# Attention side work on 4 and 8 columns: norm variances as 128x4 with Newton steps on VectorE, softmax sums through memory to 128x8

### What is the reference?

```python
def diff_attention(q1, q2, k1, k2, v, lam):
    scale = ATTN_QK_DIM ** -0.5
    s1 = jnp.einsum('bhqd,bhkd->bhqk', q1, k1, preferred_element_type=jnp.float32) * scale
    s2 = jnp.einsum('bhqd,bhkd->bhqk', q2, k2, preferred_element_type=jnp.float32) * scale
    p = jax.nn.softmax(s1, axis=-1) - lam * jax.nn.softmax(s2, axis=-1)
    return jnp.einsum('bhqk,bhkv->bhqv', p.astype(v.dtype), v)
...
        o = rms_norm(o_attn, subln_g) * (1.0 - lam_init)
```

### Which lines change?

The event ROOT leaves ScalarE: the sums of squares come out of TensorE as 128 queries by 4 groups, and VectorE takes the inverse root with an integer estimate and three Newton steps. The softmax sums are copied out at TAKE instead of being inverted there, stored, loaded back as 128 partitions by 8 columns, inverted and scaled by lambda at a new event RCP, and then stored and spread as before. The places of the later events move by 1 or 2 steps. The very last two ROOTs of each layer (`att_root_all`) stay on ScalarE.

```diff
@@ -138,7 +139,7 @@
 LA = 2
 NE = 12
 SUM_STEPS, SUM_FROM = 4, 7
-SCALE_AT, JOIN_AT, NORM_AT, ROOT_AT, SPREAD_AT, LAST_AT = 14, 15, 24, 24, 27, 37
+RCP_AT, SCALE_AT, JOIN_AT, NORM_AT, ROOT_AT, SPREAD_AT, LAST_AT = 6, 16, 17, 25, 25, 29, 39
 TAPS_AT = (7, 8, 9, 11, 12, 13)
 EARLY = ({(0, "conv"): 2, (0, 1): 1, (0, 3): 1, (0, 5): 1, (0, "v1"): 1, (0, "v3"): 2, (0, "uf"): 4,
           (4, "c0"): 2, (4, "uf"): 2,
...
@@ -201,11 +202,11 @@
             emit(it[1])
 
     def take(tn):
-        flush(("SCALE", "JOIN"), tn - 2)
+        flush(("RCP", "SCALE", "JOIN"), tn - 2)
         out.append(("TAKE", tn))
         if tn < len(tiles) - 1:
             later = CTX_LATER if len(tiles[tn][2]) == NCB else 0
-            pend.extend([at + later, (what, tn)] for at, what in ((SCALE_AT, "SCALE"), (JOIN_AT, "JOIN"), (NORM_AT, "NORM"), (ROOT_AT, "ROOT"), (SPREAD_AT, "SPREAD"), (LAST_AT, "LAST")))
+            pend.extend([at + later, (what, tn)] for at, what in ((RCP_AT, "RCP"), (SCALE_AT, "SCALE"), (JOIN_AT, "JOIN"), (NORM_AT, "NORM"), (ROOT_AT, "ROOT"), (SPREAD_AT, "SPREAD"), (LAST_AT, "LAST")))
 
     def age():
         for it in pend:
...
@@ -909,7 +920,7 @@
                 w.wait_ge(d_sq.sem, d_sq.after(n_tile(l, tn)))
                 w.wait_ge(u.emptied, u.before)
                 for g in range(4):
-                    ins = e.matmul(u.ap[32 * g:32 * g + 32, 0:128], lhsT=ones_bf[:, 0:32], rhs=sqb[n_tile(l, tn) % 2][:, g * 128:(g + 1) * 128], start=True, stop=True, tile_position=(0, 32 * g))
+                    ins = e.matmul(u.ap[:, g:g + 1], lhsT=sqb[n_tile(l, tn) % 2][:, g:512:4], rhs=ones_bf[:, 0:1], start=True, stop=True)
                 ins.then_inc(u.filled, 1)
 
             def att_norm_all(tn, bank):
...
@@ -1325,19 +1336,6 @@
                 if ti in FT[l]:
                     evict_uf(ti)
 
-            def att_root(tn):
-                n_t = n_tile(l, tn)
-                u = ps[("ss", l, tn)]
-                w.wait_ge(u.filled, u.full)
-                if n_t:
-                    w.wait_ge(a_rs.sem, a_rs.after(n_t - 1))
-                n_s = n_spread[(l, tn)]
-                if n_s >= 2:
-                    w.wait_ge(st_rs.sem, st_rs.after(n_s - 2))
-                e.activation(out=rsc[n_s % 2], in_=u.ap[:, 0:128], func=AF.Ln, scale=1.0 / 128, bias=epsT[:, 0:1]).then_inc(u.emptied, 1)
-                w.wait_ge(u.emptied, u.after)
-                e.activation(out=rsc[n_s % 2], in_=rsc[n_s % 2], func=AF.Exp, scale=-0.5).then_inc(*a_rs.one())
-
             def att_root_all(tn):
 
                 n_t = n_tile(l, tn)
...
@@ -1743,6 +1739,29 @@
                 flat = of.rearrange("p a b -> p (a b)")
                 e.tensor_tensor(out=sqb[n_t % 2], in0=flat, in1=flat, op=ALU.mult).then_inc(*d_sq.one())
 
+            def newton_done():
+                w.wait_ge(d_newton.sem, d_newton.after(d_newton.n - 1))
+
+            def att_root(arg):
+
+                u, n_s = ps[("ss", l, arg)], n_spread[(l, arg)]
+                y = rsc[n_s % 2]
+                w.wait_ge(u.filled, u.full)
+                if n_s:
+                    newton_done()
+                e.tensor_scalar(out=var, in0=u.ap[:, 0:4], scalar1=1.0 / 128, scalar2=EPS, op0=ALU.mult, op1=ALU.add).then_inc(u.emptied, 1)
+                w.wait_ge(u.emptied, u.after)
+                if n_s >= 2:
+                    w.wait_ge(st_rs.sem, st_rs.after(n_s - 2))
+                e.tensor_scalar(out=rsc_bits[n_s % 2], in0=var_bits, scalar1=-0.5, scalar2=1597463007.0, op0=ALU.mult, op1=ALU.add).then_inc(*d_newton.one())
+                for _ in range(3):
+                    newton_done()
+                    e.tensor_tensor(out=newt, in0=y, in1=y, op=ALU.mult).then_inc(*d_newton.one())
+                    newton_done()
+                    e.scalar_tensor_tensor(out=newt, in0=newt, scalar=-0.5, in1=var, op0=ALU.mult, op1=ALU.mult).then_inc(*d_newton.one())
+                    newton_done()
+                    e.scalar_tensor_tensor(out=y, in0=newt, scalar=1.5, in1=y, op0=ALU.add, op1=ALU.mult).then_inc(*d_newton.one())
+
             def att_last(arg):
                 n_t = n_tile(l, arg)
                 p, q0, kbs = att_tiles(l)[arg]
...
@@ -1750,7 +1769,7 @@
                 if (l, arg) in n_spread:
                     w.wait_ge(ld_rs.sem, ld_rs.after(n_spread[(l, arg)]))
                 else:
-                    w.wait_ge(a_rs.sem, a_rs.after(n_t))
+                    w.wait_ge(a_rs.sem, a_rs.after(n_whole[(l, arg)]))
                 e.scalar_tensor_tensor(out=mixT[:, 2 * p:2 * p + 2, q0:q0 + 256], in0=ofs[n_t % 2], scalar=gcol[:, l:l + 1], in1=rall[:].rearrange("p (a b) -> p a b", b=256), op0=ALU.mult, op1=ALU.mult).then_inc(*d_att.one())
 
 
...
@@ -1771,15 +1790,21 @@
                     e.tensor_copy(out=Osb[n_t % 2], in_=ps.pair(4)).then_inc(o.emptied, 1)
                     w.wait_ge(t_sum.sem, t_sum.after(sum_no[step_no[(l, arg, steps - 1)]]))
                     if n_t >= 2:
-                        w.wait_ge(st_rcp.sem, st_rcp.after(n_t - 2))
-                    e.reciprocal(out=Rcs[n_t % 2], in_=lsum.ap[:, 0:256]).then_inc(lsum.emptied, 1)
-                    w.wait_ge(lsum.emptied, lsum.after)
+                        w.wait_ge(st_lsum.sem, st_lsum.after(n_t - 2))
+                    e.tensor_copy(out=Rcs[n_t % 2], in_=lsum.ap[:, 0:256]).then_inc(lsum.emptied, 1)
+                elif what == "RCP":
+                    n_t = n_tile(l, arg)
+                    w.wait_ge(ld_lsum.sem, ld_lsum.after(n_t))
+                    e.reciprocal(out=Lcs[n_t % 2], in_=Lcs[n_t % 2]).then_inc(*d_inv.one())
+                    w.wait_ge(d_inv.sem, d_inv.after(n_t))
                     w.wait_ge(d_lamcol.sem, d_lamcol.after(2 * DEPTH))
-                    e.tensor_scalar(out=Rcs[n_t % 2], in0=Rcs[n_t % 2], scalar1=lamcol[:, l:l + 1], scalar2=None, op0=ALU.mult).then_inc(*d_rcp.one())
+                    e.tensor_scalar(out=Lcs[n_t % 2], in0=Lcs[n_t % 2], scalar1=lamcol[:, l:l + 1], scalar2=None, op0=ALU.mult).then_inc(*d_rcp.one())
                 elif what == "SCALE":
                     att_scale(arg)
                 elif what == "JOIN":
                     att_join(arg)
+                elif what == "ROOT":
+                    att_root(arg)
                 elif what == "LAST":
                     att_last(arg)
 
...
@@ -2144,31 +2169,43 @@
 
             for what, arg in att_order(l):
                 if what == "ROOT":
-                    n_t, n_s = n_tile(l, arg), n_spread[(l, arg)]
-                    w.wait_ge(a_rs.sem, a_rs.after(n_t))
+                    n_s = n_spread[(l, arg)]
+                    w.wait_ge(d_newton.sem, d_newton.after(10 * (n_s + 1) - 1))
                     if n_s >= 2:
                         w.wait_ge(ld_rs.sem, ld_rs.after(n_s - 2))
-                    e.dma_start(out=rs_d[n_s % 2], in_=rsc[n_s % 2][0:128:32, :]).then_inc(*st_rs.one())
+                    e.dma_start(out=rs_d[n_s % 2], in_=rsc[n_s % 2]).then_inc(*st_rs.one())
                 elif what == "SPREAD":
                     n_t, n_s = n_tile(l, arg), n_spread[(l, arg)]
                     w.wait_ge(st_rs.sem, st_rs.after(n_s))
                     if n_t:
                         w.wait_ge(d_att.sem, d_att.after(n_t - 1))
-                    e.dma_start(out=rall[:], in_=rs_d[n_s % 2].rearrange("g q -> (g q)").partition_broadcast(128)).then_inc(*ld_rs.one())
+                    e.dma_start(out=rall[:], in_=rs_d[n_s % 2].rearrange("q g -> (q g)").partition_broadcast(128)).then_inc(*ld_rs.one())
                 if what == "S" and arg[0:2] == (ATT_T[l] // 2, LOAD_AT):
                     u = ps[("S", l, arg[0], arg[1])]
                     w.wait_ge(u.filled, u.full)
                     load_dft(0)
                 if what == "TAKE":
                     n_t = n_tile(l, arg)
+                    lsum = ps[("L", l, arg)]
+                    w.wait_ge(lsum.emptied, lsum.after)
+                    if n_t >= 2:
+                        w.wait_ge(ld_lsum.sem, ld_lsum.after(n_t - 2))
+                        w.wait_ge(st_rcp.sem, st_rcp.after(n_t - 2))
+                    e.dma_start(out=lsum_d[n_t % 2], in_=Rcs[n_t % 2][0:128:32, :]).then_inc(*st_lsum.one())
+                    w.wait_ge(st_lsum.sem, st_lsum.after(n_t))
+                    if n_t:
+                        w.wait_ge(d_inv.sem, d_inv.after(n_t - 1))
+                    e.dma_start(out=Lcs[n_t % 2], in_=lsum_d[n_t % 2].rearrange("g (a j) -> (g a) j", j=8)).then_inc(*ld_lsum.one())
+                elif what == "RCP":
+                    n_t = n_tile(l, arg)
                     w.wait_ge(d_rcp.sem, d_rcp.after(n_t))
                     if n_t >= 2:
                         w.wait_ge(ld_rcp.sem, ld_rcp.after(n_t - 2))
-                    e.dma_start(out=rcp_d[n_t % 2], in_=Rcs[n_t % 2][0:128:32, :]).then_inc(*st_rcp.one())
+                    e.dma_start(out=rcp_d[n_t % 2], in_=Lcs[n_t % 2]).then_inc(*st_rcp.one())
```

(25 more changed lines are left out.)

### Where does the old version spend its time?

How to read it: one execution, slowest core, us unless ns; L and a number is a source line. 1 busy time by engine, 2 the same in 40 slices (tenths; PEclk the granted TensorE clock), 3 DMA queues, 4 the chain that set the end, 5 groups by cost and what they waited for, 6 DMA issues and landing times.

```text
span 2174.0 us, 42347 instructions; the slowest of 8 cores (2168.2 to 2174.0 us)
## 1 busy us (share of the span) xinstructions
PE 2068.9 (95%) x15158; PEld 976.2 (45%) x15158; DVE 1334.5 (61%) x1883; ACT 1029.9 (47%) x1386; POOL 368.4 (17%) x399
## 2 busy tenths in 40 slices
PE   3999999999999999999999999999999999999996
PEld 1544444444444554545544444444444444444442
DVE  1677988878564443444458768887766444344447
ACT  2443999997662111111135229999976411111124
POOL 1224344343220000000016330000013000000001
PEclk8999999999999999999999999999999999999998
DMA  9520355435803303022054005543145042302203
GB/s 168 130 88 11 73 100 113 113 75 134 232 2 59 56 4 58 1 44 40 5 136 129 1 3 102 104 104 73 46 150 144 1 73 44 58 6 39 44 1 155
DMA packets 31642, 158.67 MB, mean 73 GB/s; under 512 B 4176, under 2 KB 6224, under 8 KB 21200
## 3 DMA queue, kind: packets, MB, share of 16 engines
q0 software_dynamic: 14224, 73.93, 19.1%
q1 hardware_dynamic: 17216, 82.03, 12.2%
HBM read 211.84 MB, written 18.03 MB: 106 GB/s over the span
## 4 chain that ended last, share of the span: by engine, by line
PE 86%; DVE 4%; DMA 3%; issue 3%; ACT 3%; POOL 1%; DVEq 0%; SPq 0%; ACTq 0%; POOLq 0%
PE ps L1115 29%; PE ps L1135 14%; PE ps L871 12%; PE ps L849 7%; PE ps L1092 5%; PE ps L750 4%; PE ps L904 3%; PE ps L766 3%; PE ps L799 2%; DMA arena<-w_in 2%; DMA arena<-xT 1%; PE ps L781 1%; DVE arena L1854 1%; ACT arena L1359 1%; DVE arena L1546 1%
## 5 line engine op out<-in xcount | busy, mean ns | idle before, releaser
L1115 PE MATMUL ps<-arena 128*128 128x512 bf16 (+1 forms) x3168 | 657.2, 368 | 5.1 <-ACT arena L1478 4.4
L1359 ACT ACTIVATE arena<-ps 128x1024 bf16<-128x1024 f32 x580 | 548.2, 1031 | 22.5 <-PE ps L849 18.0
L1115 PEld LDWEIGHTS ps<-arena 128*128 128x128 bf16 x3168 | 310.2, 98 | 343.0 <-issue 8.7
L1478 ACT ACTIVATE arena<-ps 128x512 f32<-128x512 f32 (+1 forms) x198 | 113.1, 573 | 739.4 <-PE ps L1115 735.8
L1876 DVE TENSOR_TENSOR arena<-ps,arena 128x512 bf16<-128x512 f32 (+1 forms) x198 | 130.7, 661 | 486.7 <-PE ps L1115 469.5
L871 PE MATMUL ps<-arena 64*128 64x512 bf16 x2296 | 340.3, 379 | 7.5 <-DVE arena L1771 5.5
L1135 PE MATMUL ps<-arena 128*128 128x512 bf16 (+1 forms) x1584 | 336.0, 369 | 8.4 <-DVE arena L1894 8.3
L1636 DVE SCALAR_TENSOR_TENSOR arena<-arena,s_vT 128x496 f32<-128x496 bf16 (+2 forms) x360 | 321.6, 950 | 0.3 <-issue 0.3
L1894 DVE SCALAR_TENSOR_TENSOR arena<-ps,s_modT,arena 128x512 f32<-128x512 f32 (+1 forms) x432 | 297.2, 718 | 38.7 <-PE ps L1135 15.3
L849 PE MATMUL ps<-arena 64*128 64x256 bf16 x2320 | 227.6, 271 | 12.8 <-ACT arena L1359 5.3
L1135 PEld LDWEIGHTS ps<-arena 128*128 128x128 bf16 x1584 | 154.2, 98 | 181.2 <-issue 16.9
(11 more groups left out here) (134 smaller groups left out, 1699.6 us busy)
## 6 DMA issues: line engine op xcount, KB each, us to landing
arena<-w_ada POOLq DMA_DIRECT2D x24, 1024.0 KB, 9.7
arena<-w_ffn POOLq DMA_DIRECT2D x24, 1024.0 KB, 17.7
arena<-rcp SPq DMA_DIRECT2D x34, 512.0 KB, 4.1
arena<-xT SPq DMA_DIRECT2D x7, 2048.0 KB, 10.5
arena<-w_in POOLq DMA_DIRECT2D x18, 512.0 KB, 21.6
arena<-w_ffn POOLq DMA_DIRECT2D x12, 768.0 KB, 12.4
arena<-dft SPq DMA_DIRECT2D x6, 1453.5 KB, 10.2
xs<-arena SPq DMA_DIRECT2D x4, 2048.0 KB, 8.4
```

The costliest lines, as they stand in the source:

```text
L1115: ins = e.matmul(u.ap[:, 0:W], lhsT=wb[:, k, jj * 128:(jj + 1) * 128], rhs=h2T[:, k, t0:t0 + W], start=(k == 0), stop=(k == KD - 1))
L1359: e.activation(out=Ebufs[n_s % NE], in_=ps.pair(u.bank), func=AF.Exp, scale=0.125).then_inc(u.emptied, 1)
L1478: e.activation(out=sgs[n_u % 2][:, 0:W], in_=u.ap[:, 0:W], func=AF.Silu).then_inc(u.emptied, 1)
```

### How fast was the old version?

| what | before |
|---|---|
| time, median of 3 | 2176.33 us (2175.8 to 2271.25) |
| the profiled execution: own time / span of its slowest core | 2175.5 / 2174.0 us |
| busy of the span: PE, DVE, ACT, POOL | 95%, 61%, 47%, 17% |
| busy in 300 to 500 us (attention of layer 0): PE, DVE, ACT | 190.3, 162.7, 188.1 us of 200 |
| busy in 1250 to 1550 us (mostly attention of layer 1): PE, DVE, ACT | 292.5, 234.9, 255.7 us of 300 |

### Did it help?

The edit cost 5.4% of the run time.

The changed kernel takes 2293.65 us (median of 4 runs, 2292.04 to 2295.86) against 2175.8 (median of 3 runs, 2173.53 to 2176.33): ratio 1.0545, 95% interval 1.0526 to 1.0563. The profiled execution has a span of 2294.3 us on its slowest core, 120.3 us more than before.

| stretch | before | after |
|---|---|---|
| start to first copy, layer 0 | 234.8 us | 230.9 us |
| attention, layer 0 | 282.3 | 344.0 |
| between the two attentions | 803.9 | 812.7 |
| attention, layer 1 | 266.3 | 312.4 |
| last copy to the end | 586.7 | 594.3 |

What follows compares the result with a forecast made beforehand. The prediction took VectorE to become the attention's pace, 16.6 us of work plus 3.2 idle making 19.8 us a tile against 18.1. Over 32 tiles that is 55 to 80 us, taken somewhat lower: 2235 us, range 2190 to 2270.

Steps and rivals of the forecast that it cites:

- VectorE would become the pace, since TensorE cannot go on before its copy: Attention tiles: VectorE, needing 19.8 us a tile against 18.1, replaces ScalarE as the pace; TensorE must wait for VectorE's copy.
- VectorE's net work, from 15.1 to 16.6 us a tile: VectorE, each attention tile: 15.1 less 2.1 removed, plus 0.35 copy, 0.5 tiny operations and 2.8 Newton, gives 16.6 us.
- The dependent tiny operations: Newton steps on VectorE, each tile: ten to eleven dependent operations at 0.25 to 0.27 us each, 2.8 us.
- The round trip of the sums would leave VectorE idle for 3.2 us a tile: VectorE before the inversion: sums back from memory at 5.8 us, only about 2.6 us of work until then, 3.2 idle.
- 3.0 us of VectorE's idle time could be spent against it: VectorE's waits for TensorE in an 18.1 us tile: 1.13 before the modulation add, 1.90 before the copy, about 3.0 us.
- Nothing outside the tiles was in the sum: The predicted loss counted attention tiles only: 1.7 to 2.5 us over 32 tiles, 55 to 80 us.
- The range: Whole kernel: 2190 to 2270 us around a forecast of 2235 us.

### Why the direction was right and the size wrong

The main cause: with the change VectorE, which works through its events in a fixed order, cannot start most of a tile's work until the softmax sums are back from memory, and behind that it has 13 to 17 us of work, Newton's 3.0 us among it. How long the sums are away depends on the traffic beside them. In the quiet tiles of layer 1 they are back 5 to 6 us after the copy of the last tile's product, and the tile takes 18.4 to 19.3 us instead of some 17.8. Beside the 1 MB pieces of the modulation weights they take up to 10.4 us and tiles reach 25.0; in the one tile beside the transfer of the Fourier matrices they take 20.5 us and the tile 34.1. VectorE's idle time for the sums and the norm's row grew by 136 us over the kernel, its net work by 46 us, and 75 us of old slack went against that, where the two attentions grew by 108. TensorE waits 69.5 us for the copy at TAKE, where it waited 5.5.

- **VectorE would become the pace, since TensorE cannot go on before its copy.** Right. The copy's own wait for TensorE fell from 63.7 to 11.3 us.
- **VectorE's net work, from 15.1 to 16.6 us a tile.** Right: +46.2 us over 32 tiles is 1.45. The dependent tiny operations take 0.27 us from start to start, the upper end of the estimate.
- **The round trip of the sums would leave VectorE idle for 3.2 us a tile.** This is the step that failed, by its size. The new waits of VectorE (69.8 us for the sums, 66.5 for the norm's row, 4.4 for NORM) are 140.7 / 32 = 4.4 us a tile. The round trip was put together from one store that nothing held up (1.76 us) and a load taken at 2.2 us, and then used for every tile. For the quiet tiles it was right: the sums came back at 5.0 to 5.9 us, where 5.8 was predicted, and VectorE stood 2.8 to 3.7 us. Beside large transfers it was not: the same store took 1.7 us to the load's issue in a quiet tile, 6.5 in one beside a modulation piece, and 12.3 beside the Fourier matrices. With the pieces cut to an eighth the kernel took 2261.7 us, and the four slow tiles of layer 1 fell from 21.7 to 25.0 us to 18.2 to 19.7. The late row of the norm is not a second cost on top: with its use moved to a later place its wait was gone (71 to 8 us), the sums' wait was 131 us, and the time stayed at 2295.9. So the term is the sums' return alone, 3.9 us for each of 34 tiles in that kernel.
- **3.0 us of VectorE's idle time could be spent against it.** A little high: between the first and the last copies VectorE stood 86.5 us for TensorE before, 2.7 us a tile, and 78 us of it was used (75.3, or 2.35 a tile, by the groups of the whole kernel). Slack in one place is not slack in another, though: with the norm's new way alone the kernel took 2247.9 us, and VectorE stood 34.7 us at a new meeting with TensorE's sum of squares, which ScalarE had kept before. The prediction had no such wait; in the full change it is 4.4 us.
- **Nothing outside the tiles was in the sum.** The stretches behind the attentions grew by 16 us. TensorE's wait ahead of the norm sums of each layer's last two tiles rose from 2.1 to 15.3 us there, and now ends with the squares of JOIN, as their sums also go the longer way.
- **The range.** Per tile the sum gives 1.5 + 3.2 - 3.0 = 1.7 us and the measured terms 1.45 + 4.4 - 2.35 = 3.5. The first gives 55 us and the second 112, where the attentions grew by 108. With 16 us outside and 4 us won ahead of the first tile that is the 120 us of the profiled execution; the range ended at 94. Of the 118 us of the medians some 26 are the modulation pieces (32 less the 6 that the kernel before also gains) and, by the trace alone, 16 the one tile beside the Fourier matrices; no run changed that transfer.

The halves of the change apart: the sums' new way alone cost 39 us (2214.7), the norm's alone 72 us (2247.9), and together that is near the whole. It does not make Newton's arithmetic the larger cause. With its nine steps left out the changed kernel won only 13 us (2280.8), since VectorE stood longer for the transfers; in an order where the inversion stood behind them the same steps cost 134 us (2371.8 against 2238.0). The price of an operation here is its place in the loop.

Every transfer pays its time again. From the store's issue to the inversion the trace has 3.5 us in a quiet tile of layer 1, 5.6 us in one of layer 0 beside a modulation piece, and 18.8 us beside the Fourier matrices. The Trainium skill, DMA: Bandwidth & Descriptors, section "Anatomy of one DMA — SWDGE (gpsimd) path", gives a fixed cost of about 2 us, whatever the size, to a transfer on GpSimd's path, most of it spent on confirming the write. Carried over to the sums' store and load, which SyncE issues, that is an estimate of 4 us; the trace is below it in the quiet tile and far above it beside large transfers, so the measurement decides. The norm's row suffers the same way: it had left ahead of the modulation pieces and now left behind them, and landed in 11.1 us instead of 5.6 (medians in 300 to 400 us).

TensorE's clock fell in the stretch of layer 0's attention, from a mean of 1.00 to 0.91 (200 to 600 us), that is, between 2.4 and 1.2 GHz; in one tile of layer 0 six matmuls took 1.49 us after TensorE had stood for 4.45 us, 0.82 in the kernel before. The Trainium skill, TensorE: Matmul & The Clock Gate, "What's actually happening", has the clock gated by recent activity, and the trace agrees. It is taken for a consequence here, by argument and not by a run: in the changed kernel VectorE waits 11.3 us for TensorE's products and 4.4 for its NORM, so a faster TensorE had little to give. How much it added where VectorE does wait for TensorE, in the kernel with the norm's new way alone, was not tried.

What stays open: whether a better order exists for the changed kernel, and what it would take with the Fourier matrices' transfer at another place. Two orders were tried and none was faster.

### What carries over to other kernels?

An engine's idle time is slack only from the last place where it has to meet another engine up to the place where others need it; read it there, not as one sum over the tile. When work is put on memory's way to make it narrow, ask what is behind its return in the engine's fixed order, and follow the loop from one use of a shared buffer to the next: here 5 to 10 us of return plus some 15 us of work overran the 18 us of the old pace, though the work itself had grown by only 1.5 us. Price a round trip from the tile with the most traffic beside it, and not from a quiet one: the same 4 KB took 3.5 us to come back in one tile and 18.8 in another. A wait in a profile that vanishes when its instruction is moved may only have covered another; move it alone before it is counted.

### What did the runs show of the hardware?

- Eleven dependent operations on 128x4 cost VectorE 0.27 us each from start to start, of which 0.16 is the operation; a reciprocal took 1747 ns on 128x256 and 202 ns on 128x8, a copy of 128x256 out of PSUM 413 ns. So narrowing this reciprocal gains some 1.3 us of VectorE's work (75.6 less 32.5 us over 34 tiles), less than the 1.7 us of the store alone in a quiet tile.
- A small transfer is not always small in time: the store of the norm's 2 KB as 128 rows of 16 bytes landed in a median of 3.9 us over the kernel, 4.7 us in 300 to 400 us beside the modulation pieces, and the load of the sums (4 KB) in 1.5 us. The sums' store reached the load's issue in 1.7 us in a quiet tile and in 12.3 us in the tile beside a transfer of 1.45 MB that the same engine had issued 5.7 us earlier.
- The same taps (three of 128x1024) took 3.67 us in a tile of the kernel before and 4.43 us in one of layer 0 in the kernel after, and SCALE 1.50 and 1.75. Which traffic slowed them was not tried; over the kernel the mean of these taps rose only from 1291 to 1319 ns.
